# The keys' product with their norm at another place in the order of a decoder block's mixer

## The edit

It alters the order of the pieces, and no piece itself. For an even block, `skn` moves from behind `sv` of the same block to the next (odd) block, behind `rk`, `rv` and `sc` and in front of `sk`. For an odd block, `skn` moves behind the retention state's step `kv` and the queries' rotation `rq`, and `rq` now stands in front of `skn` and `un`. TensorE's order stays as it was, as `skn` has no part on it. The same list is followed by ScalarE (Ln and Exp of `skn`), SyncE (its transpose) and VectorE.

```diff
--- before.py
+++ after.py
@@ -57,21 +57,22 @@
         order += [('rk', b), ('rv', b)]
         if b + 4 < NB:
             order.append(('st', b + 4))
-        if own(b):
+        if not own(b):
+            if c > 0:
+                order += [('rgm', c), ('sqn', c)]
+            order += [('sk', b), ('sv', b)]
+            if b:
+                order.append(('kv', b - 1))
+        else:
             if c > 0:
                 order.append(('sc', c))
-        elif c > 0:
-            order += [('rgm', c), ('sqn', c)]
-        order += [('sk', b), ('sv', b)]
-        if own(b) and c > 0:
-            order.append(('u', c))
-        order.append(('skn', b))
-        if b:
-            order.append(('kv', b - 1))
-        if own(b):
+            order += [('skn', b - 1), ('sk', b), ('sv', b)]
+            if c > 0:
+                order.append(('u', c))
+            order += [('kv', b - 1), ('rq', b), ('skn', b)]
             if c > 0:
                 order.append(('un', c))
-            order += [('rq', b), ('rg', b), ('sq', b), ('rgn', b)]
+            order += [('rg', b), ('sq', b), ('rgn', b)]
             if c > 2:
                 order.append(('post', c - 2))
         if b % 4 == 3 and b + 1 < NB:
```

## What the kernel has to compute

```python
def rms_norm(t, gain):
    tf = t.astype(jnp.float32)
    return tf * lax.rsqrt(jnp.mean(tf * tf, axis=-1, keepdims=True) + EPS) * gain.astype(jnp.float32)
...
        h = rms_norm(x, g_mix[layer])
        proj = h @ w_in[layer].astype(jnp.float32)
        rq, rk, rv, rg, sq, sk, sv = jnp.split(
            proj, [R, 2 * R, 3 * R, 4 * R, 4 * R + S, 4 * R + 2 * S], axis=-1)

        rq = rotary(split_heads(rq, RET_HEADS), positions)
        rk = rotary(split_heads(rk, RET_HEADS), positions) * (RET_DK ** -0.5)
        ro = chunkwise_retention(rq, rk, split_heads(rv, RET_HEADS))
        ro = rms_norm(ro, ret_gn_g[layer][None, :, None, :])
        ro = merge_heads(ro) * jax.nn.silu(rg)

        sq = rms_norm(split_heads(sq, SB_HEADS), sb_q_g[layer][None, :, None, :])
        sk = rms_norm(split_heads(sk, SB_HEADS), sb_k_g[layer][None, :, None, :])
        so = merge_heads(stick_breaking_attention(sq, sk, split_heads(sv, SB_HEADS)))
```

## Baseline

| what | value |
|---|---|
| time, median of 3 executions | 2014.66 us (2013.73 to 2030.72) |
| the profiled execution's own time | 2030.12 us |
| its span on the slowest core (core 3) | 2028.6 us |
| spans of the eight cores | 1997.7 to 2028.6 us |
| busy share of the span: TensorE, VectorE, ScalarE, GpSimd | 68%, 64%, 52%, 20% |
| stretch 400 to 500 us, busy: TensorE, VectorE, ScalarE, GpSimd | 81.73, 67.89, 37.80, 9.73 us |
| the same stretch: granted TensorE clock, DMA share | 0.95, 0.74 |

### One profiled run, no edit

One profiled execution on the slowest core, in us unless ns is written; L12 is line 12 of the kernel. 1 busy time (PEld: TensorE's weight loads), 2 busy tenths in 40 slices (PEclk: granted clock), 3 DMA queues, 4 the chain that ended last, 5 costly groups with the idle time before them and its releaser, 6 DMA issues.

```text
span 2028.6 us, 30166 instructions; the slowest of 8 cores (1997.7 to 2028.6 us)
## 1 busy us (share of the span) xinstructions
PE 1374.3 (68%) x8044; PEld 604.6 (30%) x8044; DVE 1289.8 (64%) x2435; ACT 1061.8 (52%) x1881; POOL 402.6 (20%) x388
## 2 busy tenths in 40 slices
PE   0058787878835473567787745777777278895898
PEld 0013333333313131222333322333333123342343
DVE  4446665766665676666989857788998678332122
ACT  0213333333256467667685676776857769324432
POOL 1000001010012332223343222333322224000000
PEclk9969988999857585788999867998999599997899
DMA  9408877777358986588769744566896257563244
GB/s 159 87 21 109 112 102 94 136 128 132 63 136 140 169 162 117 104 151 154 153 148 212 153 79 86 133 143 141 168 209 149 60 115 150 156 199 108 88 146 146
DMA packets 430997, 264.57 MB, mean 130 GB/s; under 512 B 363440, under 2 KB 397232, under 8 KB 429104
## 3 DMA queue, kind: packets, MB, share of 16 engines
q1 hardware_dynamic: 406912, 202.86, 46.8%
q0 software_dynamic: 19312, 43.00, 14.3%
q10 hardware_dynamic: 4608, 16.78, 3.5%
HBM read 209.08 MB, written 35.65 MB: 121 GB/s over the span
## 4 chain that ended last, share of the span: by engine, by line
PE 29%; DVE 26%; DMA 16%; ACT 14%; issue 12%; SPq 2%; DVEq 1%; ACTq 0%; POOL 0%; POOLq 0%
PE ps L367 29%; DMA s_BIGB<-s_BIGB 11%; ACT s_BIGB L587 11%; DVE s_BIGB L789 10%; DVE s_BIGB L974 6%; ACT L587 2%; DVE s_BIGA L789 2%; DVE s_BIGB L798 2%; DVE s_BIGA L793 2%; DVE s_st L804 1%; DMA s_BIGB<-xr 1%; DMA s_BIGB<-pos 1%; SPq L1182 1%; DMA out<-s_BIGA 1%; DMA s_BIGA<-s_BIGB 1%
## 5 line engine op out<-in xcount | busy, mean ns | idle before, releaser
L587 ACT ACTIVATE s_BIGB<-ps 128x512 f32<-128x512 f32 (+4 forms) x1105 | 681.8, 689 | 328.0 <-PE ps L367 201.6
L367 PE MATMUL ps<-s_BIGA 128*128 128x512 bf16 (+1 forms) x2688 | 645.6, 393 | 45.2 <-DVE s_BIGA L793 23.1
L974 DVE TENSOR_TENSOR_SCAN s_BIGB<-s_BIGB 128x257 bf16<-128x257 f32 (+1 forms) x576 | 408.4, 752 | 249.6 <-ACT s_BIGB L587 232.6
L367 PE MATMUL ps<-s_BIGA,s_BIGB 128*128 128x512 bf16 x1472 | 376.7, 415 | 205.0 <-DVE s_BIGA L793 119.3
L1111 POOL TENSOR_TENSOR s_BIGB<-s_BIGB 128x512 bf16<-128x512 bf16 (+1 forms) x288 | 347.2, 1206 | 796.1 <-ACT s_BIGB L587 795.9
L789 DVE TENSOR_TENSOR s_BIGB<-s_BIGB 128x512 bf16<-128x512 bf16 (+3 forms) x678 | 384.4, 606 | 5.6
L367 PEld LDWEIGHTS ps<-s_BIGA 128*128 128x128 bf16 x2688 | 255.7, 101 | 346.6 <-issue 88.6
L367 PEld LDWEIGHTS ps<-s_BIGA,s_BIGB 128*128 128x128 bf16 x1472 | 148.7, 104 | 402.4 <-issue 268.7
L367 PE MATMUL ps<-s_BIGB,s_VV 128*64 128x128 bf16 x2176 | 129.6, 244 | 157.7 <-DMA s_BIGB<-s_BIGB 115.4
L367 PE MATMUL ps<-s_KT,s_sqT 64*128 64x512 bf16 (+1 forms) x576 | 122.4, 416 | 141.8 <-ACT s_BIGB L587 132.6
L789 DVE TENSOR_TENSOR s_BIGB<-ps,s_BIGB 128x256 f32<-128x256 f32 (+2 forms) x176 | 89.2, 541 | 178.5 <-PE ps L367 172.0
(11 more groups left out here) (72 smaller groups left out, 769.7 us busy)
## 6 DMA issues: line engine op xcount, KB each, us to landing
s_BIGA<-wbf SPq DMA_DIRECT2D x184, 512.0 KB, 4.0
wbf<-wsrc POOLq DMA_DIRECT2D x52, 512.0 KB, 7.4
s_BIGB<-xr ACTq DMA_DIRECT2D x32, 512.0 KB, 4.3
s_BIGB<-xt POOLq DMA_DIRECT2D x16, 512.0 KB, 9.7
s_BIGA<-xt SPq DMA_DIRECT2D x32, 256.0 KB, 5.1
out<-s_BIGA SPq DMA_DIRECT2D x32, 256.0 KB, 3.6
s_BIGA<-win POOLq DMA_DIRECT2D x7, 1024.0 KB, 38.1
s_BIGB<-s_BIGB SPq DMA_TRANSPOSE x320, 3.5
```

The source lines that it names most:

```text
L367: return pe.matmul(out, lhsT, rhs, start=start, stop=stop, skip_group_check=True)
L587: t_.up(act.activation(out=out, in_=in_, func=func, **kw), *name)
L974: t_.up(dve.tensor_tensor_scan(out=RUN[u % 2][:, hh, 0:n + 1], data0=o[:, 0, hh, 0:n + 1], data1=o[:, 1, hh, 0:n + 1], initial=first, op0= ...
```

## Expected

In the first stage (130 to 560 us) no engine was full; a loop across engines bound it. Gains of 7, 20 and some 3 us, less 12 and 6 us, gave about 12 us gained: 2003 us, range 1978 to 2022.

## On the chip

The edit cost 4.8% of the run time.

The changed kernel took 2140.47 us (median of 4 executions, 2111.43 to 2162.33) beside 2022.69 us for the kernel before on the same chip. Without the executions in which one die ran at a lower clock, which lift both medians, the ratio is 1.0477 (95% interval 1.0357 to 1.0597), so it is slower by about 5%.

A forecast was written before the change was run, and what follows sets the result against it.

The forecast's parts named there:

- queries' transpose, on its way for 14.15 us: First stage, odd block: issued 1.8 to 2 us earlier, ahead of the token load; nearly all TensorE's waits for it go.
- new wait for the gate's exponential: Odd block: the exponential (0.69 us) waits for the normed output, then VectorE for it; cost 0.8 us a pair, 12 us.
- bank of the even keys, freed later: Freed behind the next scores' mask, so the values' projection may wait 0.4 us; cost 6 us over 15 pairs.
- 7 us of gain from an earlier rotation: Next keys' rotation starts near 412.9 instead of 413.4, 0.5 us a pair, if scores need not await the queries' transpose.
- last 3 us of gain: First stage: some 3 us more gained from the longest transpose waits, added to the other terms.
- 20 us of gain from the queries' transpose: First stage: TensorE's waits for the rotated queries' transpose go nearly all, about 20 us, 1.3 us a pair.
- product's wait of 2.35 us: Even block: the keys' product waited 2.35 us, with the next keys' rotation behind it; moving it lets that rotation start earlier.
- strongest way to the other side: Transpose stays late because of the loads beside it, leaving only the two new waits, 18 us: 2032 us; no chance given.

## Review

### Why the prediction was wrong: the waits were seen, their new neighbours were not

The main cause of the measured 4.8% is that the queries' rotation, put ahead of the odd keys' product and of the normed output, moves the transposes of these two into the 3 us in which GpSimd issues the token load and the weight copies. Beside each other all of them are slow: the output's transpose took 18.9 us instead of 2.6 us, GpSimd's token load 15.2 us instead of 8.8 us. With only this half of the change, in the odd blocks, the kernel took 2.8% more than before, and VectorE stood 89.5 us waiting for the odd keys' transpose, whose source the next keys' product overwrites. With GpSimd's issue held back until the three transposes had landed, that wait was 5.0 us and the loss 0.6%; with the whole change the loss fell in the same way from 4.8% to 1.4%. Holding back also let ScalarE's own token load out ahead of GpSimd's in most pairs (by the median of the eight cores ScalarE waited 12 us for it, and 22 us in the kernel before), so a part of these gains may be one that the kernel before would have had as well.

The second cause feeds on the first: the even keys' Ln and Exp had moved behind a square on ScalarE that waits for that token load. With ScalarE's norm alone at its old place the loss was 3.0%, and with the square moved behind the retention output's square instead 2.9%. The two parts overlap, since a square that waits less holds up less; they are not to be added.

Point by point:

- The prediction had the queries' transpose, on its way for 14.15 us in the pair shown, land early if it left ahead of the loads, and TensorE's waits for it go. That was right: its median fell from 13.5 us to 4.7 us, and the 19.5 us of waits went.
- The new wait for the gate's exponential was put at 0.8 us a pair; 0.9 us was measured with the odd blocks' half of the change alone and GpSimd's loads held back (13.3 us in 15 waits).
- The bank of the even keys, freed later, was put at 0.4 us a pair. With the even blocks' half of the change alone TensorE waited 11.6 us in 15 waits, 0.8 us each: the right place, twice the size.
- The 7 us of gain from an earlier rotation of the odd block's retention keys did not come. With the even blocks' half alone VectorE's wait for the norm did fall, from 49.8 us to 4.0 us, but the rotation then stood for TensorE's projection instead (77.8 us, before 21.5 us), and the kernel took 1.5% more.
- The last 3 us of gain, for the longest waits for the transpose, had no row of their own: the 19.5 us already were all of these waits, and the sum counted 23 us.
- The step that failed was the 20 us of gain from the queries' transpose, counted as if an earlier issue of one transfer cost the others nothing. The prediction followed the queries' transpose out of the loads and did not ask which transposes took its place there. The odd keys' product came 2.3 us of rotation later and the normed output behind it, and their transposes were then issued at 453.44 and 454.75 us, after the token load at 452.47 us, where they had left at 425.60 and 427.83 us ahead of a load at 428.72 us. The trace before had all it needed: the queries' transpose issued at 402.38 us, 1.6 us after a token load, took 14.15 us, and the output's transpose, issued 0.9 us ahead of the next token load (427.83 against 428.72 us), took 2.6 us by the median.
- A second omission was that `skn`, the norm and product of the keys, moved on ScalarE too. The prediction took the product's wait of 2.35 us as gone and had no term for a norm that comes later. But a piece of the list is on every engine. In the odd block ScalarE's first piece is the square that waited 48.0 us in 13 waits for its load in the kernel before, with nothing behind it that was wanted; the change put the norm behind it, and on the slowest core VectorE's wait for the norm went from 49.8 us to 93.6 us, while ScalarE's for the load went to 126.6 us. By the median of the eight cores the norm's wait stayed (50 and 55 us) where the forecast had it gone; with the even blocks' half alone, and the load on time, it was 8 us.
- The strongest way to the other side was named as a queries' transpose that stays late, for 2032 us. The loss came by the reverse: that transpose was early and the others late, and the time was beyond the range.

The Trainium skill, in DMA: Bandwidth & Descriptors, section Queues, rings and completion order, says that each DMA engine goes round between the queues that have work for it, a packet at a time. The traces agree in so far as no queue was kept waiting for the other to end: with the odd blocks' half alone, from 440 to 466 us, GpSimd's queue took 48.8% of the engines' time and the transposes' 47.1%, and both were slow, 18.6 us for GpSimd's token load and 23.5 us for the odd keys' transpose. How the engines took turns packet by packet was not looked at.

Open: the even blocks' half alone took 1.5% more, some 30 us, while the one wait that was named in it is 11.6 us. In the profiles its stage ends 11 us later by the median of the eight cores (556 instead of 545 us), which is of that size; where the rest comes from, and how much of the rotation's longer wait for TensorE lies on the path, was not separated. The clock was not separated either. It is not likely to be the cause: the cores' mean granted clock was 0.844 to 0.860 with the whole change and 0.861 to 0.872 before, but with the odd blocks' half alone, 2.8% slower, it was 0.856 to 0.868. Whether holding GpSimd's loads back would have made the kernel before faster was not tried, and the losses of 1.4% and 0.6% that it left are measured against that kernel without it.

### What to carry to other kernels

When a piece of work that ends in a transfer moves by 2 us, look at what else is issued to the DMA engines in that time, and follow not the transfer that gets out of the crowd but those that get into it; an idle stretch of the DMA engines ahead of a burst of loads is worth keeping for the small transfers that someone waits for. When one list orders all engines, read the move on each of them: the harm may be on an engine that the change was not about, behind a wait that cost nothing where it stood. And see who reuses the source of a transfer: a single buffer turns a slow transfer that nobody reads soon into a wait at the head of the next block.

### What the runs showed of the hardware

- A 128x512 bf16 transpose took 2.5 to 3.1 us from issue to landing when it left ahead of a 512 KB load and two weight copies, and 16 to 19 us when it left among them or just behind them (medians of the output's transpose; the slow ones are of the changed kernel and of the three variants that kept its order in the odd blocks and its loads).
- The collision cost the DMA engines work, not only order. From 130 to 560 us they were busy for a share of 0.77 and moved 88 GB/s in the changed kernel, against 0.68 and 104 GB/s in the kernel before and 0.65 and 102 GB/s with the change and GpSimd's loads held back. It was the transposes' queue that took more: 33.8% of the engines' time for 9.32 MB, against 23.0% for 11.94 MB and 19.0% for 11.28 MB.
- A 512 KB token load that ScalarE issued 1.2 to 1.4 us behind GpSimd's load and copies took 18 to 19 us, though the transposes ahead of it had landed; issued ahead of them or together with them it took 4.7 to 6.2 us (whole change, GpSimd's loads held back).
